# A mixture of experts by groups of four experts, redone by single experts, with its output evicted by ScalarE and VectorE

### What is the reference?

```python
def moe_ffn(h, w_router, b_router, w_gate, w_up, w_down):
    n_tok = h.shape[0]
    scores = jax.nn.sigmoid((h @ w_router).astype(jnp.float32))
    biased = scores + b_router.astype(jnp.float32)
    grouped = biased.reshape(n_tok, N_GROUPS, EXPERTS_PER_GROUP)
    group_score = jnp.sum(lax.top_k(grouped, TOP_K_EXPERTS)[0], axis=-1)
    best_group = jnp.argmax(group_score, axis=-1)
    in_group = jnp.take_along_axis(grouped, best_group[:, None, None], axis=1)[:, 0]
    _, local = lax.top_k(in_group, TOP_K_EXPERTS)
    expert_idx = best_group[:, None] * EXPERTS_PER_GROUP + local
    wts = jnp.take_along_axis(scores, expert_idx, axis=1)
    wts = wts / jnp.sum(wts, axis=-1, keepdims=True)
    gate = jnp.einsum('tk,tke->te', wts, jax.nn.one_hot(expert_idx, N_EXPERTS, dtype=jnp.float32))
    hid = jax.nn.silu(jnp.einsum('td,edf->tef', h, w_gate)) * jnp.einsum('td,edf->tef', h, w_up)
    hid = hid * gate[:, :, None].astype(hid.dtype)
    return jnp.einsum('tef,efd->td', hid, w_down)

# in each of the two first layers (16 experts, 256 hidden channels each):
x = layer_norm(DEEPNORM_ALPHA * x + (1.0 + g_m) * mix, ln_mix_g[l], ln_mix_b[l])
h = x * (1.0 + sc_f) + sh_f
y = moe_ffn(h.reshape(bsz * seq, d), w_router, b_router, w_gate[l], w_up[l], w_down[l])
x = layer_norm(DEEPNORM_ALPHA * x + (1.0 + g_f) * y.reshape(bsz, seq, d), ln_ffn_g[l], ln_ffn_b[l])
```

### What does the change do?

The norm ahead, the routing, the products and the way back become one stage. The unit is one expert with up to 128 of its tokens: 16 units, one for each expert, and 7 more for tokens that found their expert's first unit full, 23 in all. The first nine pieces of weights are loaded at once at the start of the stage, in a ring of nine with six places for high parts. Token rows are stored to memory; GpSimd gathers the rows of each unit from there with an indirect DMA, TensorE turns them, ScalarE and VectorE split them. The output of a unit is weighted with its gates as it leaves PSUM, the first half by ScalarE and the second by VectorE, and an indirect DMA scatters its rows to memory. At the end the two rows of each token are loaded back, and added and turned by matmuls with the identity. `DIRECT` is empty, so every product is of three matmuls.

```diff
-MOE_RING = 6
-MOE_HI = 4
+N_EXPERTS = 16
+OVER = 7
+UNITS = N_EXPERTS + OVER
+NOWHERE = 5000
+MOE_RING = 9
+MOE_HI = 6
+DIRECT = ()
 
 
...
+class ExpertUnits:
+
+
+    def __init__(self, K, direct=()):
+        self.K, self.direct = K, direct
+        self.steps = [(0, 0), (0, 1)]
+        for n in range(UNITS):
+            self.steps += [(n + 1, 0), (n + 1, 1)] if n + 1 < UNITS else []
+            self.steps.append((n, 2))
+        self.index = {step: s for s, step in enumerate(self.steps)}
+        self.split = [s for s, (n, part) in enumerate(self.steps) if not (part == 2 and n in direct)]
+        self.start = [self.loaded(s).n for s in range(MOE_RING)]
...
+    def place(self, i):
+
+        K, piece = self.K, 8 * BC
+        if i < 3:
+            return K.ring[:, i, :], K.ring_lo[:, i, :]
+        if i < 7:
+            cols = slice((i - 3) * piece, (i - 2) * piece)
+            return K.scr[:, cols], K.scr_r[:, cols]
+        cols = slice((i - 7) * piece, (i - 6) * piece)
+        return K.BIG[:, cols], K.bigr[:, cols]
+
+    def raw(self, s):
+        return self.place((s + 3) % MOE_RING)[0]
+
+    def lo(self, s):
+        return self.place((s + 3) % MOE_RING)[1]
+
+    def ordinal(self, s):
+        return self.split.index(s)
+
+    def hi(self, s):
+        return self.place(MOE_RING + self.ordinal(s) % MOE_HI)[1]
+
+    def split_hi(self, s_, s):
+        if s >= len(self.steps) or s not in self.split:
+            return
+        o = self.ordinal(s)
+        s_.wait_ge(*self.loaded_at(s))
+        if o >= MOE_HI:
+            s_.wait_ge(self.used.sem, self.used.at(self.split[o - MOE_HI] + 1))
+        s_.copy(self.hi(s), self.raw(s)).then_inc(self.w_hi.up(), 1)
+
+    def split_lo(self, v, s):
+        if s >= len(self.steps) or s not in self.split:
+            return
+        v.wait_ge(self.w_hi.sem, self.w_hi.at(self.ordinal(s) + 1))
+        v.tensor_tensor(self.lo(s), self.raw(s), self.hi(s).bitcast(F32), ALU.subtract).then_inc(self.w_lo.up(), 1)
...
+    def s(self, s, between):
+        K = self.K
+        s.wait_ge(self.logits.sem, self.logits.at(1))
+        s.copy(self.by_expert_sb, K.ps[0:N_EXPERTS, 0, :]).then_inc(self.by_expert.up(), 1)
+        for n in range(2):
+            self.copy_h(s, n)
+        s.wait_ge(self.by_token.sem, self.by_token.at(1))
+        s.activation(self.scores, K.ps[:, 1, 0:64], ACT.Sigmoid).then_inc(self.scored.up(), 1)
+        for n in range(2, 2 * ST):
+            self.copy_h(s, n)
+            if n == 3:
+                between(s, 1)
+        for n in range(2, 5):
+            between(s, n)
...
         for e in range(4):
             do(v.memset(rank[:, :, e:e + 1], float(4 - e)))
-        v.wait_ge(sg.sem, sg.at(1))
-        do(v.tensor_tensor(biased.rearrange("p (t g) e -> p t (g e)", g=4),
-                           buf(0).rearrange("p (t n) -> p t n", n=16),
+        for pad in pads:
+            do(v.memset(pad[:, 0:8], 0.0))
+        between(v, 0)
+        between(v, 1)
+        v.wait_ge(self.scored.sem, self.scored.at(1))
+        do(v.tensor_tensor(per_expert(T1[:, 64:128]), per_expert(self.scores),
                            K.br[:, :].unsqueeze(1).to_broadcast([P, ST, 16]), ALU.add))
...
+        do(v.tensor_tensor(self.rows, c["iota"].unsqueeze(1).to_broadcast([P, 8, P]),
+                           rows_at.unsqueeze(2).to_broadcast([P, 8, P]), ALU.is_equal))
+        do(v.tensor_tensor(of_units, c["unit"].unsqueeze(1).to_broadcast([P, 8, UNITS]),
+                           units.unsqueeze(2).to_broadcast([P, 8, UNITS]), ALU.is_equal))
+        v.tensor_tensor(self.ids, of_units, c["id"].unsqueeze(2).to_broadcast([P, 8, UNITS]), ALU.mult).then_inc(self.placed.up(), 1)
+        v.tensor_tensor(self.gate_of, of_units, gates.unsqueeze(2).to_broadcast([P, 8, UNITS]), ALU.mult).then_inc(self.gated.up(), 1)
...
+        ids = K.ps[:, 0, 0:UNITS]
+        v.wait_ge(self.tabled.sem, self.tabled.at(1))
+        do(v.tensor_scalar(z, ids, 0.5, None, ALU.is_lt))
+        do(v.tensor_scalar(low, ids, float(S) + 0.5, -float(S), ALU.is_gt, ALU.mult))
+        do(v.scalar_tensor_tensor(out=low, in0=low, scalar=-1.0, in1=ids, op0=ALU.add, op1=ALU.add))
+        v.scalar_tensor_tensor(out=self.to_gather, in0=z, scalar=c["gather"], in1=low, op0=ALU.mult,
+                               op1=ALU.add).then_inc(self.indexed.up(), 1)
+        do(v.tensor_tensor(found, z, c["scatter"], ALU.mult))
+        v.scalar_tensor_tensor(out=self.to_scatter, in0=found, scalar=-1.0, in1=ids, op0=ALU.add,
+                               op1=ALU.add).then_inc(self.indexed.up(), 1)
+        between(v, 2)
+        v.wait_ge(self.gates_tabled.sem, self.gates_tabled.at(1))
+        v.tensor_copy(K.g_cols[:, 0:UNITS], K.ps[:, 1, 0:UNITS]).then_inc(self.gates.up(), 1)
+        between(v, 3)
+        between(v, 4)
...
+    rows = lambda n: K.H[:, n % 3 * D:(n % 3 + 1) * D]
+    part = lambda n, lo: K.t1r[:, (2 * lo + n % 2) * D:(2 * lo + n % 2 + 1) * D]
+    y = lambda n: K.T2[:, n % 2 * D:(n % 2 + 1) * D]
+    joined_rows = K.BIG[:, 0:16 * S].rearrange("p (q n c) -> p q n c", q=4, n=2 * ST)
+    t_of = lambda c: (K.rstd, K.work)[c % 2][:, :]
...
+        norm_pe(pe)
+        route.pe(pe)
+
+        def turn_rows(n):
+            pe.wait_ge(gathered[n % 3].sem, gathered[n % 3].at(16 * (n // 3 + 1)))
+            for half in range(2):
+                if n >= 1:
+                    pe.wait_ge(x_lo.sem, x_lo.at(2 * (n - 1) + half + 1))
+                for c in range(4):
+                    ins = pe.transpose(K.ps[:, 6 + half, c * P:(c + 1) * P], rows(n)[:, (4 * half + c) * P:(4 * half + c + 1) * P],
+                                       K.ident[:, :])
+                ins.then_inc(x_turned.up(), 1)
...
         def down(n):
...
+            s = moe.index[n, 2]
+            moe.wait_for_weight(pe, s)
+            if n in moe.direct:
+                pe.wait_ge(t_hi.sem, t_hi.at(n + 1))
+            else:
+                pe.wait_ge(t_lo.sem, t_lo.at(len([m for m in range(n + 1) if m not in moe.direct])))
...
+            for half in range(2):
+                if n >= 1:
+                    out_of = (y_out, y_out_v)[half]
+                    pe.wait_ge(out_of.sem, out_of.at(n))
+                cols, bank = slice(half * S, (half + 1) * S), K.ps[:, 4 + half, :]
+                for f in range(2):
+                    if n in moe.direct:
+                        raw = moe.raw(s).rearrange("p (f d) -> p f d", f=2)
+                        ins = pe.matmul(bank, hidden(n)[:, f * P:(f + 1) * P], raw[:, f, cols], start=(f == 0), stop=(f == 1))
+                        continue
+                    hi, lo = (x.rearrange("p (f d) -> p f d", f=2) for x in (moe.hi(s), moe.lo(s)))
+                    t_h, t_l = (hidT(n, i)[:, f * P:(f + 1) * P] for i in range(2))
+                    pe.matmul(bank, t_h, hi[:, f, cols], start=(f == 0), stop=False)
+                    pe.matmul(bank, t_h, lo[:, f, cols], start=False, stop=False)
+                    ins = pe.matmul(bank, t_l, hi[:, f, cols], start=False, stop=(f == 1))
+                ins.then_inc(y_ready.up(), 1)
+                if half == 1:
+                    pe.wait_ge(y_ready.sem, y_ready.n)
+                    pe.nop().then_inc(used.up(), 1)
...
+        turn_rows(0)
+        turn_rows(1)
         gate_up(0, 0)
         gate_up(0, 1)
-        for n in range(N):
-            if n + 1 < N:
+        for n in range(UNITS):
+            if n + 1 < UNITS:
                 gate_up(n + 1, 0)
             turn(n)
-            if n + 1 < N:
+            if n + 2 < UNITS:
+                turn_rows(n + 2)
+            if n + 1 < UNITS:
                 gate_up(n + 1, 1)
             down(n)
 
-    def s_(s_):
-        def split(s):
-            if s < NB:
-                s_.wait_ge(*moe.loaded_at(s))
-                if s >= MOE_HI:
-                    s_.wait_ge(used.sem, used.at(s - MOE_HI + 1))
-                s_.copy(moe.hi(s), moe.slot(s)[0]).then_inc(w_hi.up(), 1)
-
-        def out_hi(b):
-            s_.wait_ge(used.sem, used.at(moe.index[4 * b + 3, 2] + 1))
+        for c in range(DC):
+            q = c // 2
+            if c % 2 == 0:
+                pe.wait_ge(*moe.loaded_at(q + moe.after_all(q)))
+            if c >= 4:
+                pe.wait_ge(weighed.sem, weighed.at(c - 3))
+            for t in range(ST):
+                for j in range(2):
+                    ins = pe.matmul(K.ps[:, c % 4, t * P:(t + 1) * P], joined_rows[:, q, ST * j + t, c % 2 * P:(c % 2 + 1) * P],
+                                    K.ident[:, :], start=(j == 0), stop=(j == 1))
+            ins.then_inc(joined.up(), 1)
...
+        def rows_hi(n):
             for half in range(2):
...
+                s.wait_ge(x_turned.sem, x_turned.at(2 * n + half + 1))
+                s.copy(part(n, 0)[:, half * S:(half + 1) * S], K.ps[:, 6 + half, :]).then_inc(x_hi.up(), 1)
+
+        def out(n):
+            if n == 0:
```

(207 more changed lines are left out.)

338 lines of the change are left out of this document (150 added, 188 removed).

### What does the profiler show before the change?

The page is one execution under the profiler, slowest core; times in us unless marked ns, Lnnn a source line. Parts: engine busy times, 40 slices in busy tenths (PEclk is TensorE's granted clock), DMA queues, the critical chain, the costliest instruction groups (busy, mean ns, idle before and its releaser), DMA issues. The chain is left out here.

```text
span 3393.1 us, 47466 instructions
## 1 busy us (share of the span) xinstructions
PE 3118.5 (92%) x19158; PEld 2528.9 (75%) x19158; DVE 2229.8 (66%) x3348; ACT 1341.7 (40%) x1913; POOL 749.7 (22%) x679
## 2 busy tenths in 40 slices
PE   8986888999999688999899798899999998999999
PEld 7883667887785567888686587777888887777887
DVE  6888756996787765799564674554533695755424
ACT  2234634774322643677322322232222436622322
POOL 0227511001134722000350241211000246410000
PEclk8996888999998888899999898999999998999999
DMA  7740003995552000799122000022222222222222
GB/s 279 265 169 16 1 19 151 373 374 203 176 179 75 1 23 38 276 375 353 62 87 81 14 4 2 2 81 87 87 99 100 87 89 71 72 87 87 99 91 83
DMA packets 62282, 408.81 MB, mean 120 GB/s; under 512 B 7664, under 2 KB 9328, under 8 KB 14960
## 3 DMA queue, kind: packets, MB, share of 16 engines
q1 hardware_dynamic: 56304, 363.84, 29.6%
q0 software_dynamic: 5760, 41.95, 3.5%
HBM read 396.31 MB, written 2.10 MB: 117 GB/s over the span
## 5 line engine op out<-in xcount | busy, mean ns | idle before, releaser
L146 PE MATMUL ps<-t_part,weight_hi 128*128 128x512 f32 x2024 | 802.6, 397 | 18.5 <-DVE scr_part L519 13.2
L148 PE MATMUL ps<-t_part,ring_lo 128*128 128x512 f32 x2024 | 792.9, 392 | 0.0
L471 ACT CAST weight_hi<-ring 128x2048 fp32r<-128x2048 f32 x140 | 267.3, 1909 | 742.1 <-PE ps L148 742.1
L147 PE MATMUL ps<-scr_part,weight_hi 128*128 128x512 f32 x1384 | 544.3, 393 | 0.0
L481 DVE TENSOR_TENSOR ring_lo<-ring,weight_hi 128x2048 fp32r<-128x2048 f32 x140 | 334.6, 2390 | 280.2 <-ACT weight_hi L471 280.1
L146 PEld LDWEIGHTS ps<-t_part,weight_hi 128*128 128x128 f32 x2024 | 383.6, 190 | 101.9 <-issue 14.9
L148 PEld LDWEIGHTS ps<-t_part,ring_lo 128*128 128x128 f32 x2024 | 383.4, 189 | 81.0
L147 PEld LDWEIGHTS ps<-scr_part,weight_hi 128*128 128x128 f32 x1384 | 263.8, 191 | 57.5 <-issue 3.3
L147 PE MATMUL ps<-big_part,weight_hi 128*128 128x512 f32 x768 | 300.6, 391 | 0.0
L147 PEld LDWEIGHTS ps<-big_part,weight_hi 128*128 128x128 f32 x768 | 145.3, 189 | 30.2
L1049 POOL TENSOR_TENSOR h<-x 128x512 f32<-128x512 f32 x4 | 9.1, 2279 | 649.7 <-DVE x L2458 649.7
(11 more groups left out here) (699 smaller groups left out, 6972.6 us busy)
## 6 DMA issues: line engine op xcount, KB each, us to landing
ring<-in_w_moe SPq DMA_DIRECT2D x84, 1024.0 KB, 5.1
t<-in_w_moe SPq DMA_DIRECT2D x84, 1024.0 KB, 5.1
ring<-in_w SPq DMA_DIRECT2D x64, 1024.0 KB, 4.9
t<-in_w_ada POOLq DMA_DIRECT2D x40, 1024.0 KB, 6.0
ring<-in_w_in SPq DMA_DIRECT2D x32, 1024.0 KB, 7.0
ring<-in_even_in SPq DMA_DIRECT2D x15, 1024.0 KB, 4.9
ring<-in_qkv SPq DMA_DIRECT2D x12, 1024.0 KB, 4.9
ring<-in_w_out SPq DMA_DIRECT2D x8, 1024.0 KB, 4.8
```

Of the source, the lines that this page charges most:

```text
L146: pe.matmul(bank, w_hi, x_hi, start=first, stop=False)
L147: pe.matmul(bank, w_hi, x_lo, start=False, stop=False)
L148: return pe.matmul(bank, w_lo, x_hi, start=False, stop=last)
L471: s.copy(K.w_hi[:, g % 2, :], K.ring[:, g % NSLOT, :]).then_inc(self.w_hi.up(), 1)
```

### How long did it take before?

| | before |
|---|---|
| device time, median of 3 | 3400.13 us (3390.85 to 3403.4) |
| the profiled execution, its span | 3393.1 us |
| PE busy | 3118.5 us, 92% |
| DVE busy | 2229.8 us, 66% |
| ACT busy | 1341.7 us, 40% |
| POOL busy | 749.7 us, 22% |
| DMA packets, bytes | 62282, 408.81 MB |
| HBM read, written | 396.31 MB, 2.10 MB |

### Faster or slower?

The edit cost 1.4% of the run time.

The changed kernel takes 3442.59 us (median of 4 runs, 3431.97 to 3459.94) against 3399.21 us before (median of 4, 3390.85 to 3403.4): a ratio of 1.0136, 95% interval 1.0102 to 1.017. It is slower by 1.4%, where I had forecast 3336 us. The profiled execution spans 3430.2 us against 3393.1, so 37.1 us are there to be found.

A forecast was written before the change was run, and what follows sets the result against it. VectorE was to replace TensorE as the bound of a unit; gains of 24 (head), 6 (units) and 6 us (tail) make 36 a layer, 72 in all, giving 3328 us, with waits 3336, between 3285 and 3385.

The forecast's parts named there:

- The head: From the norm's end to the first sigmoid, each layer: 46 to 48 us, 24 us sooner than before.
- The pace of a unit: Expert products: VectorE takes over as bound, 23 units of 10.0 us take 230 us, 6 less a layer.
- all waits between engines: Whole kernel: some of the 72 us gain given back for waits, from 3328 to 3336 us.
- The other side: Expert products: VectorE's in-order waits make units 12.4 us, each layer loses 19, kernel 3438 us; chance of slower 0.11.
- The tail: Each layer's end: last scatter, four 1 MB reloads and 64 small matmuls take about 22 us against 28, 6 less.

### Why was the prediction wrong?

**The main cause.** The change put GpSimd's gather of a unit's rows behind the scatter of an earlier unit's output, and that scatter behind VectorE's eviction. In every third unit or so the gather was issued about 4 us before its rows were wanted, and took 8 to 12 us to land beside the weight loads. TensorE waited 83.9 us for gathers, and behind each of the six long stalls of the first layer it restarted at about half clock (0.50 to 0.53). With nothing but the gather moved ahead of the scatter the idle fell to 8.3 us and the kernel took 3331.42 us, 2% less than before the change.

**The head (routing, first weights, first rows), 24 us a layer: right.** I put the first sigmoid 46 to 48 us behind the norm instead of 71; it came 48.6 and 48.1 us behind it.

**The pace of a unit: the size right, the reason wrong, and the step that failed.** I said that VectorE takes over as the bound and that 23 units of 10.0 us take 230 us, 6 less than before. The steady unit took 9.9 us. (The 28 units of before took 233.9 and 233.1 us, not 236; 28 times the 8.3 us that I read would have been 232.) But with VectorE's half of the eviction given to ScalarE, with gathers early, 14 units took 137.95 us against 137.97, with VectorE busy 126 us against 135; TensorE, with 9.55 us of work in each 9.85, paces them. The term failed where it multiplied: 23 times a unit holds only if each finds its rows there. I added up what each engine has to do, and left out the order in which GpSimd does it and the time from a gather's issue to its landing; for all waits between engines I had put 8 us, and those for gathers alone took 83.9. The units took 274.6 and 269.4 us instead of 230, or 11.9 and 11.7 us a unit on the average. With the gather ahead they took 220.7 us in either layer, and the whole stretch 38 us a layer less than before the change, where I had forecast 36. That this is so near is luck in part: the units came out 9 us shorter than 230 and the tail 6 longer than 22.

**The other side: the time right, the engine wrong.** My strongest way to be slower was a unit of 12.4 us because VectorE waits in its order for rows, turns and output banks, and 3438 us; measured were 11.9 us and 3442.59 us. That the times agree to 5 us is luck in part: the units took 10 to 16 us less than the 285 of that forecast, and the tail 6 more than its 22. The in-order wait that did it was GpSimd's. VectorE's order mattered through it: with the eviction moved ahead of one 2.28 us subtraction the kernel took 3394.23 us, and with ScalarE evicting both halves 3382.41 us. So VectorE's half, put where it was, cost some 60 us, though its 0.75 us of work cost nothing in the units once gathers were early. I gave all ways to be slower 0.11, which was too little for a path of three engines and two DMAs in each unit that no row of before had priced.

**The tail, 6 us a layer: wrong, and small.** I took 22 us for the way back to token order, the last scatter, four reloads and the small matmuls against 28. Measured from the last eviction it was 28.2 and 27.5 us against 29.1 and 27.5, a gain of 1 and 0. From the end of the eviction (832.5) to the first step of x (845.39) 13 us pass in which hardly anything but the two trips through memory happens.

**The clock: left out.** TensorE's busy time in the first layer's units is 226.3 us at a mean granted clock of 0.92, against 211.8 us at 1.00 with the gather ahead: 14.5 us that no wait shows. In the second layer it is 12.7 us. Behind each layer the next stage's first matmuls, up to its first subtraction, take 1.6 and 1.8 us longer than before at the lower clock.

### What carries over to other kernels?

For an engine that issues DMAs in order, write down for each DMA what must have happened before its issue, when its data are wanted, and how long it lands beside the traffic of that moment; a prefetch that stands behind a store of results is no prefetch. It can be moved ahead as soon as its own buffer is free, which here was a whole unit earlier, without any more memory. And price a long stall of TensorE at more than its length: behind the stalls of 3.8 to 8.2 us here its next 3.5 us of work ran at about half clock.

### What did the runs show of the hardware that I had not expected?

A gather of one unit's rows landed 4.2 us after its issue when clear of other traffic, and mostly 7 to 13 us after it beside weight loads and behind a scatter (median 10.1 with the gather ahead, where the DMA share over 14 units was 0.97 at 365 GB/s). What the weights and what the scatter ahead of it add was not taken apart.

The issue of a gather or scatter, as the profile shows GpSimd's span of it, took about 1.0 us or 1.9 to 3.1 us, with the same instruction. It goes with what VectorE does at that moment. Of the 46 issues of the first layer in the changed kernel, the 24 that came in the course of a 2.28 us subtraction of a weight piece all ended 0.87 to 0.96 us after that subtraction's end, and the other 22 took 0.97 to 1.02 us, some with weight loads under way. With the gather ahead, 41 issues are of the long kind and 5 of the short. In the long units both the scatter and the gather behind it are of the long kind, which puts some 4 us (2.83 and 3.10 us instead of twice 1.0) into the chain that the rows wait for. No run isolated it: what the old order takes without those subtractions beside the issues is open.
